# Mixture of experts: the loop over overflow chunks moved from behind the first pair of experts to behind the last

### What is the reference?

```python
def hier_moe(h, p):                       # 4 groups of 8 experts, width 256
    ...                                   # combine: weights of the token's 2 experts, else 0
    a = jnp.einsum('td,edf->tef', t, p['w1'])
    u = jnp.einsum('td,edf->tef', t, p['w3'])
    y = jnp.einsum('tef,efd->td', jax.nn.silu(a) * u * combine[:, :, None], p['w2'])
    return y.reshape(B, L, D)
...
    x = x + g2 * hier_moe(h, p)
```

### What was edited?

On each of the five engines the overflow loop stands behind the loop over the pairs. Its body is the same. TensorE waits for the last pair's results to be taken before it enters it. ScalarE and VectorE are changed as TensorE is, without new waits.

```diff
@@ SyncE
-            sp.wait_ge(s_slot, 1)
-            n_x = sp.value_load(xinfo[0:1, XCH:XCH + 1], min_val=0, max_val=XCH)
-            overflow(sp, n_x, load_chunk)
-
             for p in range(PAIRS - 2):
                 sp.wait_ge(s_A, p + 1)
                 load_w13(2 * p + 4)
                 load_w13(2 * p + 5)
                 sp.wait_ge(s_Y, p + 1)
                 load_w2(2 * p + 4)
                 load_w2(2 * p + 5)
+
+            sp.wait_ge(s_slot, 1)
+            n_x = sp.value_load(xinfo[0:1, XCH:XCH + 1], min_val=0, max_val=XCH)
+            overflow(sp, n_x, load_chunk)
@@ TensorE
                 project([(0, lower, hT[:, p % 2, :, 0:C]), (C, upper, hT[:, p % 2, :, C:P])],
                         psum[:, 2 + p % 2, :]).then_inc(s_Y, 1)
-                if p:
-                    continue
-
-                pe.wait_ge(s_xTd, 2)
-                pe.wait_ge(s_slot, 1)
...
-                overflow(pe, n_x, chunk)
+
+            pe.wait_ge(s_ya, PAIRS)
+            pe.wait_ge(s_yd, PAIRS)
+            pe.wait_ge(s_hT, PAIRS)
+            pe.wait_ge(s_slot, 1)
...
+            overflow(pe, n_x, chunk)
@@ GpSimd
                 if p >= 2:
                     put_rows(p - 2)
-                if p != 1:
-                    continue
-                pool.wait_ge(s_slot, 1)
...
-                overflow(pool, n_x, chunk)
             put_rows(PAIRS - 2)
             put_rows(PAIRS - 1)
+            pool.wait_ge(s_slot, 1)
...
+                gather(x_rows[0:C, :], xtab[0:C, 0:1], x_in)
+                pool.wait_ge(x_yd, x + 1)
...
+                scatter(x_rows[0:C, :], xtab[0:C, 1:2], x_st)
+                pool.wait_ge(x_st, (x + 1) * 16)
...
+            overflow(pool, n_x, chunk)
```

More of the change, by code:

```diff
@@ L993, in _, with chunk @@
                         psum[:, 2 + p % 2, :]).then_inc(s_Y, 1)
-                if p:
-                    continue
-                pe.wait_ge(s_xTd, 2)
-                pe.wait_ge(s_slot, 1)
[L999 to L1011, removed]
-                overflow(pe, n_x, chunk)
+            pe.wait_ge(s_ya, PAIRS)
+            pe.wait_ge(s_yd, PAIRS)
+            pe.wait_ge(s_hT, PAIRS)
+            pe.wait_ge(s_slot, 1)
+            n_x = pe.value_load(xinfo[0:1, XCH:XCH + 1], min_val=0, max_val=XCH)
+            def chunk(x):
+                pe.wait_ge(x_in, (x + 1) * 16)
+                rows_T(x_rows).then_inc(x_T, 1)
+                pe.wait_ge(x_Td, x + 1)
+                pe.wait_ge(x_w, (x + 1) * 16)
+                hidden([(0, x_wexp, x_xgT)]).then_inc(x_A, 1)
+                pe.wait_ge(x_h, x + 1)
+                hidden_T(x_gate).then_inc(x_hf, 1)
+                pe.wait_ge(x_hT, x + 1)
+                project([(0, x_wexp, x_hT_sb)], psum[:, 3, :]).then_inc(x_Y, 1)
+                pe.wait_ge(x_yd, x + 1)
+            overflow(pe, n_x, chunk)
         @block.scalar
@@ L1233, in _, with chunk @@
                 A(y_sb[:, p % 2, 0:512], psum[:, 2 + p % 2, 0:512], ACT.Copy, scale=pair_w[:, p]).then_inc(s_ya, 1)
-                if p:
-                    continue
[L1237 to L1249, removed]
+            act.wait_ge(s_slot, 1)
+            n_x = act.value_load(xinfo[0:1, XCH:XCH + 1], min_val=0, max_val=XCH)
+            def chunk(x):
+                act.wait_ge(x_T, x + 1)
+                A(x_xgT, psum[:, 0, :].rearrange("p (k n) -> p k n", k=KD)[:, :, 0:C], ACT.Copy) \
+                    .then_inc(x_Td, 1)
+                act.wait_ge(x_A, x + 1)
+                A(x_gate[0:C, :], psum[0:C, 1, 0:FE], ACT.Tanh, scale=0.5).then_inc(x_th, 1)
+                act.wait_ge(x_Y, x + 1)
+                A(x_rows[0:C, :], psum[0:C, 3, :], ACT.Copy, scale=x_wt[0:C]).then_inc(x_yd, 1)
+            overflow(act, n_x, chunk)
         @block.vector
@@ L1714, in _, with chunk @@
                                 ALU.mult).then_inc(s_yd, 1)
[L1715 to L1732, removed]
+            dve.wait_ge(s_slot, 1)
+            n_x = dve.value_load(xinfo[0:1, XCH:XCH + 1], min_val=0, max_val=XCH)
+            def chunk(x):
+                dve.wait_ge(x_th, x + 1)
+                v.scalar_tensor_tensor(out=x_gate[0:C, :], in0=x_gate[0:C, :], scalar=1.0,
+                                       in1=psum[0:C, 1, 0:FE], op0=ALU.add, op1=ALU.mult).then_inc(x_g, 1)
+                dve.wait_ge(x_g, x + 1)
+                v.tensor_tensor(x_gate[0:C, :], x_gate[0:C, :], psum[0:C, 1, FE:2 * FE], ALU.mult) \
+                    .then_inc(x_h, 1)
+                dve.wait_ge(x_hf, x + 1)
+                v.tensor_copy(x_hT_sb, psum[:, 1, 512:512 + 2 * P]
+                              .rearrange("p (f n) -> p f n", f=2)[:, :, 0:C]).then_inc(x_hT, 1)
+            overflow(dve, n_x, chunk)
             dve.wait_ge(loaded["g2r"], 16)
@@ L1843, in _, with chunk @@
                     put_rows(p - 2)
-                if p != 1:
-                    continue
-                pool.wait_ge(s_slot, 1)
[L1847 to L1861, removed]
-                overflow(pool, n_x, chunk)
             put_rows(PAIRS - 2)
             put_rows(PAIRS - 1)
+            pool.wait_ge(s_slot, 1)
+            n_x = pool.value_load(xinfo[0:1, XCH:XCH + 1], min_val=0, max_val=XCH)
+            pool.sem_inc(x_pause, 1)
+            def chunk(x):
+                pool.wait_ge(x_idx, (x + 1) * 16)
+                pool.wait_ge(x_pause, 2 * x + 1)
+                pause(2).then_inc(x_pause, 1)
+                gather(x_rows[0:C, :], xtab[0:C, 0:1], x_in)
+                pool.wait_ge(x_yd, x + 1)
+                pool.wait_ge(x_pause, 2 * x + 2)
+                pause(2).then_inc(x_pause, 1)
+                scatter(x_rows[0:C, :], xtab[0:C, 1:2], x_st)
+                pool.wait_ge(x_st, (x + 1) * 16)
+                pool.wait_ge(x_go, x + 1)
+                pause(3).then_inc(x_go, 1)
+            overflow(pool, n_x, chunk)
             for i, t in enumerate(BY_POOL):
```

### Where does the old version spend its time?

How to read it: one execution, slowest core, us unless ns; L and a number is a source line. 1 busy time by engine, 2 the same in 40 slices (tenths; PEclk the granted TensorE clock), 3 DMA queues, 4 the chain that set the end, 5 groups by cost and what they waited for, 6 DMA issues and landing times.

```text
span 1241.9 us, 10559 instructions
## 1 busy us (share of the span) xinstructions
PE 1053.4 (85%) x4244; PEld 554.8 (45%) x4244; DVE 296.5 (24%) x521; ACT 192.2 (15%) x328; POOL 99.2 (8%) x117
## 2 busy tenths in 40 slices
PE   3899989977699899999999999999638797777770
PEld 1455545534455455555555555445533233332220
DVE  4214221244454201110110111123441011111116
ACT  3114330022154300000000000001101111111110
POOL 0000100034300000000000000001100211111003
PEclk9899999989699999999999999999659898999995
DMA  9552450010000542012102201240617599999946
GB/s 379 216 213 75 197 225 0 4 74 1 0 1 1 203 178 89 20 69 89 52 36 89 82 7 68 111 193 34 237 37 296 202 427 427 426 425 426 418 186 265
DMA packets 27734, 201.18 MB, mean 162 GB/s; under 512 B 6641, under 2 KB 7345, under 8 KB 15025
## 3 DMA queue, kind: packets, MB, share of 16 engines
q1 hardware_dynamic: 22928, 190.17, 38.1%
q0 software_dynamic: 4768, 10.49, 2.4%
HBM read 193.37 MB, written 14.09 MB: 167 GB/s over the span
## 4 chain that ended last, share of the span: by engine, by line
PE 80%; DVE 7%; issue 5%; DMA 4%; ACT 2%; POOL 1%; SPq 0%; ACTq 0%; DVEq 0%; POOLq 0%
PE psum L607 31%; PE psum L951 11%; PE psum L608 8%; PE psum L880 6%; PE psum L967 5%; PE psum L723 3%; PE psum L799 3%; DMA r_w<-in_w_ada 2%; PE psum L813 2%; PE psum L616 2%; PE psum L823 1%; PE psum L710 1%; PE psum L757 1%; PE psum L902 1%; PE psum L775 1%
## 5 line engine op out<-in xcount | busy, mean ns | idle before, releaser
L607 PE MATMUL psum<-r_h,r_w 128*128 128x512 f32 x704 | 365.2, 601 | 3.7 <-DVE r_d L1537 2.2
L608 PEld LDWEIGHTS psum<-r_h,r_w 128*128 128x128 f32 x704 | 134.9, 192 | 170.8 <-issue 170.8
L608 PE MATMUL psum<-r_h,r_w 128*128 128x128 f32 x704 | 136.0, 275 | 0.0
L607 PEld LDWEIGHTS psum<-r_h,r_w 128*128 128x128 f32 x704 | 107.9, 194 | 8.3 <-issue 8.3
L951 PE MATMUL psum<-r_w,lruw 128*64 128x512 f32 x128 | 63.2, 651 | 24.6 <-issue 24.6
L1562 DVE SCALAR_TENSOR_TENSOR sqbuf<-r_ys,psum 128x640 f32<-128x640 f32 x24 | 19.7, 821 | 243.7 <-PE psum L608 243.7
L1192 ACT ACTIVATE r_ys<-psum 128x640 f32<-128x640 f32 x32 | 22.5, 703 | 340.7 <-PE psum L608 340.7
L951 PE MATMUL psum<-r_a,r_ckv 128*64 128x512 f32 x128 | 61.6, 638 | 14.3 <-issue 13.1
L880 PE MATMUL psum<-r_w,r_bv 128*128 128x512 f32 x160 | 71.0, 605 | 2.0 <-DVE r_bv L1572 2.0
L951 PE MATMUL psum<-r_ys,lruw 128*64 128x512 f32 x128 | 63.4, 653 | 0.0
L951 PE MATMUL psum<-r_c,r_ckv 128*64 128x512 f32 x128 | 61.8, 640 | 0.0
(11 more groups left out here) (333 smaller groups left out, 1275.2 us busy)
## 6 DMA issues: line engine op xcount, KB each, us to landing
r_a<-in_w_ada SPq DMA_DIRECT2D x8, 2048.0 KB, 7.8
r_w<-in_w_gate SPq DMA_DIRECT2D x8, 2048.0 KB, 7.7
r_a<-in_w_e SPq DMA_DIRECT2D x8, 2048.0 KB, 18.7
r_c<-in_w_e SPq DMA_DIRECT2D x8, 2048.0 KB, 23.9
r_w<-in_w_e SPq DMA_DIRECT2D x8, 2048.0 KB, 18.7
r_ys<-in_w_e SPq DMA_DIRECT2D x8, 2048.0 KB, 23.6
r_a<-in_w_e SPq DMA_DIRECT2D x8, 1024.0 KB, 20.6
r_c<-in_w_e SPq DMA_DIRECT2D x8, 1024.0 KB, 23.7
```

Of the source, the lines that this page charges most:

```text
L607: mm(o[:, 0:NLAT], w, x[:, 0:NLAT], **flags)
L608: return mm(o[:, NLAT:NT], w, x[:, NLAT:NT], **flags)
```

### How fast was the old version?

| | |
|---|---|
| time, median of 3 (lowest to highest) | 1244.0 us (1243.2 to 1244.04) |
| the profiled execution: its time, its span | 1243.78 us, 1241.9 us |
| TensorE busy over the span, mean granted clock | 85%, 0.934 |
| expert pairs and overflow chunk, by the chain of waits | about 934 to 1209 us |
| DMA engines busy, 960 to 980 us; 1000 to 1180 us | 0.18 (59 GB/s); 1.00 to 1.02 (419 to 428 GB/s) |
| DMA engines busy, 1200 to 1210 us | 0.00 |
| weight loads of a pair, issue to landing (median) | 18.7 and 24 us for `w1`, `w3` (2 MB each), 20.6 and 23.7 us for `w2` (1 MB each) |

### What did the forecast say?

The prediction took the loop from the second pair on to be bound by weight loads; 24 us added at the end less 20 us gained made it 4 us slower, about 1247.5 us. It forecast 1247 us, between 1241 and 1252 us.

### Faster or slower?

The edit hardly moved the run time (+0.39%).

The changed kernel took 1249.28 us (median of 11, 1246.14 to 1254.52) against 1244.18 us before (median of 11): a ratio of 1.0039, with a 95% interval of 1.0024 to 1.0053, so 5.1 us slower (3.0 to 6.6). In a second set of runs it took 1247.20 us against 1244.24 us, a ratio of 1.0026 (1.0013 to 1.0039).

The account below looks back on a forecast made before the run.

Parts of the forecast that it names:

- the hole in the weight stream: After the first pair: DMA engines nearly idle, about 958.3 to 979.5 us, because pair 3's loads wait behind the chunk.
- What the old place cost: Chunk after pair 0: moving it lets the weight stream move up by about 20 us, less than the loads' earlier issue.
- the 21.7 us of TensorE's delay: Between pair 0's end at 948.7 and pair 1's start at 970.4 us: 21.7 us that the change removes.
- the 24 us by which the next loads are issued earlier: Weight loads behind pair 1's products: issued near 955.5 instead of 979.5 us, before the queue is empty.
- The chunk's 3 MB: The overflow chunk's weight load: it now arrives during the last pair, at no cost.
- What the new place costs: Chunk alone at the end, nothing overlapping: read-back may start about 1236.7 us, 24 us after the last scatter landed before.
- 2 for TensorE's clock: In the chunk at the end: about 2 us for a clock that falls in the gap before it.
- The sum: Whole kernel: 24 us added at the end less 20 us gained in the stream, 4 us slower, about 1247.5 us.
- The other side: Stream moves up 24 us, chunk costs only 20 as the clock holds: about 1240 us; faster by over 0.2%: chance 0.13.

### Why was the prediction right?

The kernel became 5.1 us slower (1244.18 to 1249.28 us; 3.0 us in a second set of runs). The main cause: the overflow chunk is a serial chain over five engines, with nothing beside it where it now stands. It adds 23 to 27 us between the last pair's result and the read-back of the results (5.0 us before, 28.3 and 31.7 us in two profiles after), while filling the hole in the weight stream that it used to make gives back at most 20 us (20.1 and 16.8 us in the same two). Taking the gather alone out of that chain, by issuing it earlier, brought the time back to 1243.92 us, within the noise of the kernel before; that shows that the end sets the time.

- *What the old place cost: about 20 us, the hole in the weight stream, not the 21.7 us of TensorE's delay or the 24 us by which the next loads are issued earlier.* Right. From the first load that waits for a pair to the last pair's result, the kernel before took 265.9 us and the changed one 245.8 us in the second profile: 20.1 us less. In the first profile it was 249.1 us, since the last pair ran at a lower clock (products 8.80 instead of 7.10 us, projection 5.36 instead of 3.65). That is not the chunk's doing: with the chunk's load and arithmetic left out, the stretch was 249.0 us, with the same two durations.
- *The chunk's 3 MB arrive under the last pair at no cost.* Right, by the same comparison.
- *What the new place costs: 24 us, of which 2 for TensorE's clock.* Right in kind: 23.3 and 26.7 us. The clock's part was 2.3 us in one profile and 5.3 in the other, where it fell once more for the chunk's projection (5.36 instead of 3.66 us), so this is the term that was sized too small for the latter. Its cause is shown by six dummy matmuls in the 6.9 us in which TensorE waits for the chunk's rows: the clock stayed at 1.00, the chunk took 15.9 instead of 18.2 us, and the kernel 1244.67 instead of 1247.20 us on the same chip.
- *The sum: 4 us slower.* Right, with some luck in the size: it is the difference of two terms of 20 us and more, each of which moved by over 3 us between two executions, and the medians fell within about 1 us of it. With the clock held the difference is nearly nothing: 20.9 us (25.9 less 5.0) against 20.1 (measured 0.4 us slower, interval from 0.5 us faster to 2.7 us slower). So the sign of the outcome hangs on the clock as much as on the placement: the two places of the chunk cost almost the same, 20 and 21 us, and the low clock adds 2.5 us by the medians (2.3 and 5.3 in the profiles).
- *The other side, 1240 us, if the stream moved up by 24 us and the end cost 20.* The stream moved by 20.1 us only. The end did cost about that, 20.9 us, where the clock was held, but in the changed kernel it did not hold.

A third place showed that the chunk's price is its length on TensorE, not the place alone. With the chunk behind the third pair from the end, where no weight load waits for it, the kernel took 1251.26 us: TensorE stood or worked for the chunk for 26.2 us, and had only about 4.5 us of waits there to fill.

### What carries over to other kernels?

A serial chain of small steps over many engines cost about its length at all three places tried here, since the engine that runs it had little time to spare at each. Before moving it, ask at both places how much would have been idle anyway: here a hole of 20 us in the weight stream was exchanged for 21 us or more at the end. What pays is to shorten the chain or to lay its steps under other work: its gather, issued earlier, was worth 3.3 to 5.4 us, clock included. And count what the gaps do to TensorE's clock: here 2.5 us by the medians, half of the whole difference or more.

### What did the runs show of the hardware?

- After 6.9 us (in the second profile 6.5 us) without work, TensorE began the chunk at a granted clock of 0.50; after a wait of 2.8 us, in the run with the gather issued earlier, at 1.00. A short wait is no surety, though: before the last pair's first products TensorE waited 2.7 us in both profiles of the changed kernel, and they took 8.80 us in the first (granted clock 0.67 in their first 3.1 us) and 7.10 us in the second (1.00). How long the low clock lasted differed between two executions of the same kernel: the first products took 9.85 and 8.57 us, against 7.09 at the full clock. The Trainium skill ("TensorE: Matmul & The Clock Gate", section "What's actually happening") says of the start of a kernel that the number of slow matmuls varies between runs of the same kernel; here it does so behind a gap, as the two profiles show.
- So the clock falls without such a gap too: the last pair's projection took 3.65 to 3.67 us in five profiles and 5.36 or 5.37 us in three, the kernel without the chunk among these. Together with the products ahead of it this moves single executions by up to 3.4 us, so a difference of 3 us needs medians, not two profiles.
- A float32 matmul of 64x512 is two instructions, 0.43 us each in a row at the full clock (28 instructions, 11.98 us, for 14 matmuls).
- Behind a loop of 5 by 4 rounds that ran one body, TensorE stood 6.1 us before its next work, and GpSimd 4.0 us (964.27 to 970.36 and 967.96 to 971.98 us in the kernel before; the same 6.1 and 4.0 us with the chunk behind the third pair from the end). That this is the way out through the remaining rounds is inferred; no run separates it.
- A small load issued behind megabytes of queued weights took about as long as they did: the index table landed 20.7 us after its issue, the 1 MB weight loads of that kernel after 20.8 to 24.2 us (medians).
